# Beginning all 88 cache copies from ScalarE's DMA queue in the convolution stage

## The chip, the cores and the metric

The kernel runs on one core of one Trainium2 chip. The metric is the device time of one execution in microseconds (us). The core has TensorE (PE, matmuls; PEld its weight loads), VectorE (DVE), ScalarE (ACT), GpSimd (POOL) and SyncE (SP). SP and ACT each have a DMA queue of their own into which they put transfers; the transfers of both are carried out by the same 16 DMA engines.

## The reference, cut to what matters

The model is one step of a two-layer decoder for a prompt of 512 tokens and 8 samples of 8 new tokens (576 tokens in all), in float32. Layer 0 is a gated convolution mixer, layer 1 a dilated attention mixer; each ends in a residual and a LayerNorm.

```python
# layer 0
a, gl, z = split(x @ w_in)                  # 1024 -> 3 * 1024
u   = a * sigmoid(gl)
c   = layer_norm(depthwise_conv31(concat(state, u)) + b)
x   = layer_norm(ALPHA * x + (silu(c) * silu(z)) @ w_out)
# layer 1: q, k, v for three windows (128, 512, 2048 rows), z
for g in groups:
    k_ctx = concat(cache[g].k, k)           # samples: cached rows, then the new ones
    out[g] = banded_attention(q, k_ctx, v_ctx)
    kept[g] = last rows of concat(cache[g], new rows)
x   = layer_norm(ALPHA * x + (merge(out) * silu(z)) @ w_out)
```

The step also returns the updated caches: for each of 8 samples and each window, the old rows without the 8 oldest, and then the 8 new ones. The old rows pass from input to output unchanged. They are the copies of this case: pure DRAM-to-DRAM moves, on whose data no computation waits.

## The kernel before, in words

Activations lie with channels on the 128 partitions, in 8 chunks of 128 channels. A weight *unit* is a block of 1024 rows by 128 columns (128 partitions of 4,096 bytes, 512 KB). Each unit passes through five hands. SP loads it into one of four `landing` slots (`load_unit`, L275 to L278). ACT rounds it into `w_hi` (`split_hi`, L784 to L790, two buffers). POOL makes the rest, `w_lo`. PE multiplies it in 48 matmuls (`unit`, L417, with the matmuls at L426 and L427), and ACT or DVE takes the result out of PSUM. SP may load unit n + 4 once POOL has split unit n (`w_split`), and ACT may split unit n + 2 once PE is done with unit n (`proj_done`).

The stages in order:

1. **Convolution**, 8 chunks `j` of three units each (gate, value, z). ACT takes the sigmoid of the gate unit (L833), DVE multiplies it into the value unit (`value`, L1082) to give `u_in`, and DVE, ACT and POOL share the 31 taps of the depthwise convolution (L1103 is DVE's tap line, L821 and L825 are ACT's). PE starts chunk j + 1 when `u_in` of chunk j is there. SP stores two small pieces of `u_in` a chunk (`store_u`, L288 to L293: 128 rows each).
2. **LayerNorm and output projection**, 8 units. ACT waits until all sixteen `store_u` transfers have landed (L844) and then makes the mean (L794).
3. **Attention**, four head groups of 20 units each; the loop is `group` on each engine. In groups 1 to 3 SP also streams 52 tiles of cached keys and values for the group before (`ring`, five slots, L353), and stores the new keys and values (L364).
4. **Tail**: the cached tiles of the last group, the second output projection and LayerNorm.

The program of each engine is written out by hand; an engine executes it strictly in order, and a wait holds everything behind it on that engine. This holds for SP's transfers as well: a load that has to wait for its slot holds the copies written behind it.

The cache is copied in 88 pieces by `copy_rows`: per sample, eight pieces of the 2048-row window (2,040 KB each), two of the 512-row window (2,016 KB each) and one of the 128-row window (960 KB). A piece is cut into `COPY_RUNS` equal contiguous runs: 32 runs of 65,280 or 64,512 bytes, or 16 of 61,440. Before, all of them stand in SP's program, spread between the loads: 16 in the convolution chunks, 8 right behind them (L329), 8 between the loads of the output projection, 6 more at L337, and 50 in the attention groups. The semaphore `copied` is waited for only at SP's very end (L406).

Of the kernel before, what the change touches and what calls it, by code (L numbers as in the profile page):

```python
# [29 lines left out]
D = 1024  # L30
KC = D // P
SEQ = 512
NB = 8
NQ = 8
# [23 lines left out]
U_CH = len(KINDS)  # L58
# [27 lines left out]
COPY_ROWS = (120, 252, 255)  # L86
COPY_RUNS = (16, 32, 32)
# [9 lines left out]
def build(nc, d, o):  # L97
    with ExitStack() as ctx:
# [3 lines left out]
        def sem(name):  # L102
            return ctx.enter_context(nc.semaphore(name))
# [151 lines left out]
        copied = sem("copied")  # L255
# [17 lines left out]
        @block.sync  # L273
        def _(sp):
            def load_unit(n, slot):  # L275
                sp.wait_ge(w_split, n + 1)
                sp.dma_start(landing[:, slot, :], d["w_units"][bass.ds(n, 1)].rearrange("a p m -> (a p) m"))\
                    .then_inc(w_landed[slot], 16)  # L278

            def copy_rows(g, b, piece):  # L280

                n = COPY_ROWS[g] * 2 * D
                src = d[f"cache{g}"][bass.ds(b, 1), (piece * n + NQ * 2 * D):(piece * n + NQ * 2 * D + n)]
                dst = o[f"kept{g}"][bass.ds(b, 1), piece * n:piece * n + n]
                sp.dma_start(dst.rearrange("a (r m) -> (a r) m", r=COPY_RUNS[g]),
                             src.rearrange("a (r m) -> (a r) m", r=COPY_RUNS[g])).then_inc(copied, 16)

            def store_u(j):  # L288

                sp.wait_ge(u_done, 2 * j + 4)  # L290
                sp.wait_ge(state_in, 16)
                sp.dma_start(o["conv_p"][:, j, :], u_in[:, j, SEQ:SEQ + HALO]).then_inc(u_stored, 16)
                sp.dma_start(o["conv_s"][:, j, :], u_in[:, j, US + NQ * NB:UW]).then_inc(u_stored, 16)  # L293


            def load_x(h):
                sp.dma_start(res[:, 2 * h:2 * h + 2, :], d["xT"][:, 2 * h:2 * h + 2, :]).then_inc(x_in[h], 16)

            def load_first(n):
                sp.dma_start(landing[:, n, :], d["w_units"][n]).then_inc(w_landed[n], 16)  # L300

            def load_const(i, dst, name):
                sp.dma_start(dst, d[name]).then_inc(consts_in[i], 16)

            load_first(0)
            for h in range(4):
                load_x(h)
                if h == 1:
                    load_first(1)
            load_const(0, vec[:, :, :], "vec")  # L310
            load_first(2)
            load_first(3)
            sp.wait_ge(made, 6)
            sp.dma_start(u_in[:, :, US:US + HALO * NB], d["state"]).then_inc(state_in, 16)
            for i, (dst, name) in enumerate(((ident[:, :], "ident"), (mask_p[:, :, :], "mask_p"),
                                             (mask_s[:, :, :], "mask_s"), (head_mask[:, :], "head_mask"),
                                             (pick[:, :], "pick"))):
                load_const(i + 1, dst, name)


            for j in range(KC):
                for i in range(3):
                    load_unit(3 * j + i + LAND, (3 * j + i) % LAND)
                    if i < 2:
                        copy_rows(2, j, i)
                if j:
                    store_u(j - 1)
            store_u(KC - 1)
            for b in range(NB):  # L329
                copy_rows(1, b, 0)  # L330

            with sp.Fori(0, 2) as it:
                for m in range(4):
                    load_unit(N_OUT0 + it * 4 + m + LAND, m)
                    copy_rows(2, it * 4 + m, 3)

            for ch in range(2):  # L337
                for piece in (6, 7):
                    copy_rows(2, ch, piece)
                copy_rows(2, KC - 2 + ch, 2)  # L340


            def load_tile(hg, t):


                last = t - RING if t >= RING else t - TILES_HG + (TILES_HG - 1 - t) // RING * RING
                sp.wait_ge(tile_used, RING + hg * TILES_HG + last + 1)
                which, tt = divmod(t, TILES)
                if which == 4:
                    sp.dma_start(ring[:, t % RING, :], d["w_units"][N_OUT1 + tt]).then_inc(tile_in[t % RING], 16)  # L350
                    return
                src = d["k_tiles" if which < 2 else "v_tiles"]
                sp.dma_start(ring[:, t % RING, :],  # L353
                             src[bass.ds((hg * 2 + which % 2) * TILES + tt, 1)].rearrange("a p m -> (a p) m"))\
                    .then_inc(tile_in[t % RING], 16)

            def store_kv(hg, m):

                ch, i = divmod(m, U_CH)
                kind, g = KINDS[i]  # L360
                if kind not in "kv":
                    return
                sp.wait_ge(qkv_out, hg * U_HG + m + 1)
                sp.dma_start(o["kv_new"][bass.ds((hg * 2 + ch) * 6 + g * 2 + "kv".index(kind), 1)]  # L364
                             .rearrange("a p n -> (a p) n"), kT[:, g, :] if kind == "k" else vT[:, g % 2, :])\
                    .then_inc(k_stored[g] if kind == "k" else v_stored[g % 2], 16)

            def load_group(hg, first):

                for m in range(U_HG):  # L370
                    ch, i = divmod(m, U_CH)
                    load_unit(N_IN1 + hg * U_HG + m + LAND, m % LAND)
                    if i:
                        store_kv(hg, m - 1)
                    if not first:
                        for t in range(STEP_AT[m], STEP_AT[m + 1]):
                            load_tile(hg - 1, t)

                    if i == U_CH - 1:
                        copy_rows(0, hg * 2 + ch, 0)  # L380
                        copy_rows(1, hg * 2 + ch, 1)
                    if first and i >= 2:
                        copy_rows(2, i - 2, 4 + ch)
                    if not first and i == U_CH - 1:
                        copy_rows(2, (hg - 1) * 2 + ch, 2)
                    if not first and i >= U_CH - 2:
                        copy_rows(2, hg * 2 + ch, 6 + i - (U_CH - 2))
                    if i == U_CH - 1:
                        store_kv(hg, m)

            load_group(0, True)
            with sp.Fori(1, HG) as hg:
                load_group(hg, False)
            for t in range(TILES_HG + LAND):
                load_tile(HG - 1, t)
                if t in TAIL_LOADS:
                    n = N_OUT1 + LAND + TAIL_LOADS.index(t)
                    load_unit(n, n % LAND)

            for k in range(KC):  # L400
                sp.wait_ge(ln_act, 2 * KC + k + 1)
                sp.dma_start(o["yT"][:, k, NS:NT], res[:, k, NS:NT]).then_inc(y_stored, 16)
            sp.wait_ge(sample_out, SAMPLE_STEPS)
            sp.dma_start(o["yT"][:, :, 0:NS], ys[:, :, :]).then_inc(y_stored, 16)

            sp.wait_ge(copied, 16 * NB * (1 + 2 + 8))  # L406
            for g in range(NG):
                sp.wait_ge(k_stored[g], 16 + 16 * KC)
            sp.wait_ge(v_stored[0], 16 + 16 * 2 * KC)
            sp.wait_ge(v_stored[1], 16 + 16 * KC)  # L410
            sp.wait_ge(u_stored, 16 * 2 * KC)
            sp.wait_ge(y_stored, 16 * (KC + 1))
# [370 lines left out]
        def _(act):  # L783
# [30 lines left out]
            def products(j, ws):  # L814

                for w in ws:
# [6 lines left out]
                    else:  # L823
                        act.wait_ge(tap_added, j * (ACT_TAPS - 1) + w)
                        act.activation(tap_prod[:, w - 1, :], x, ACT.Copy, scale=vec[:, j, w:w + 1]).then_inc(tap_done, 1)  # L825

            for j in range(KC):
                for i in range(3):
                    n = 3 * j + i
                    split_hi(0, 0, 0, n + 2)  # L830
                    if i == 0:
                        act.wait_ge(proj_done, n + 1)
                        act.activation(sg[:, j % 2, :], tok(n % 2), ACT.Sigmoid).then_inc(gate_done, 1)  # L833
                    if i == 2:
                        act.wait_ge(proj_done, n + 1)
                        act.activation(zs[:, j, :], tok(n % 2), ACT.Copy).then_inc(z_done, 1)
                        products(j, range(3))
                    elif j:
                        products(j - 1, range(3, 6) if i == 0 else range(6, ACT_TAPS))
# [731 lines left out]
```

## Time and profile before

| what | value |
|---|---|
| runs of the kernel | 1429.28 us median of 3 (1426.87 to 1437.67) |
| span of the profiled execution | 1427.2 us |
| PE busy | 1227.7 us (86%) |
| DVE busy | 675.7 us (47%) |
| ACT busy | 417.3 us (29%) |
| POOL busy | 437.3 us (31%) |
| moved by DMA | 373.89 MB, mean 262 GB/s |

The profile gives the span of one execution, 1427.2 us from its first instruction to its last; the three timed runs lie around that, their median 2.1 us above it. Busy shares are means over stages with different limits; the stage tells more. MB are millions of bytes, KB are 1,024 bytes.

### The profile page before, as it was taken

The numbers are of one execution on the slowest core, as the hardware profiler recorded it, in microseconds if no ns is written. First come the engines' busy times: TensorE is split into PE (matmuls) and PEld (weight loads), VectorE is DVE, ScalarE is ACT, GpSimd is POOL, SyncE is SP. The second block draws the span as 40 slices with busy tenths as digits, with TensorE's granted clock in tenths as the row PEclk, the third lists the DMA queues.
The fourth block names the chain that finished last, engine by engine and source line by source line (L and its number), as shares of the span: only waits on it lengthen the run. The fifth ranks groups of instructions, "written<-read, shape, count | busy, mean of one in ns | idle before, by whom it ended". The sixth has DMA issues, their size and how long they took to land.

```text
span 1427.2 us, 26411 instructions
## 1 busy us (share of the span) xinstructions
PE 1227.7 (86%) x10716; PEld 1075.4 (75%) x10716; DVE 675.7 (47%) x1471; ACT 417.3 (29%) x633; POOL 437.3 (31%) x205
## 2 busy tenths in 40 slices
PE   7656565745969999999999989999989999997996
PEld 7656565525959989789788879878868978876656
DVE  5999999967571140423420333250160351056234
ACT  4322222433234332412322322232232242142112
POOL 3656565604345313212112112212202212213200
PEclk9878787866989999999999999999999999999997
DMA  9844444395999959966957947957965895797763
GB/s 372 326 166 165 165 165 165 112 327 204 357 334 351 356 183 372 349 225 249 357 189 267 377 152 252 355 204 268 344 233 198 309 323 202 289 337 268 265 242 105
DMA packets 65916, 373.89 MB, mean 262 GB/s; under 512 B 10240, under 2 KB 12672, under 8 KB 62976
## 3 DMA queue, kind: packets, MB, share of 16 engines
q1 hardware_dynamic: 65792, 372.18, 72.3%
q8 instruction: 84, 1.38, 0.4%
q14 instruction: 40, 0.33, 0.1%
HBM read 354.53 MB, written 192.21 MB: 383 GB/s over the span
## 4 chain that ended last, share of the span: by engine, by line
PE 58%; DVE 26%; issue 7%; DMA 5%; ACT 3%; SPq 1%; DVEq 0%; POOL 0%; ACTq 0%
PE pairA L426 11%; PE pairB L426 11%; PE pairA L427 8%; PE pairB L427 8%; DVE res L1103 8%; DVE odd_sum L1103 5%; DMA ring<-k_tiles 4%; PE pairC L547 3%; DVE res L1122 2%; DVE res L1125 2%; PE pairA L711 2%; PE pairB L711 2%; ACT probs L894 1%; PE pairD L501 1%; PE pairC L501 1%
## 5 line engine op out<-in xcount | busy, mean ns | idle before, releaser
L993 POOL TENSOR_TENSOR w_lo<-landing,w_hi 128x1024 fp32r<-128x1024 f32 x120 | 292.3, 2436 | 821.9 <-ACT w_hi L790 821.9
L790 ACT ACTIVATE w_hi<-landing 128x1024 fp32r<-128x1024 f32 x120 | 127.0, 1058 | 612.9 <-PE pairB L427 283.8
L426 PE MATMUL pairA<-act_hi,w_hi 128*128 128x320 f32 x416 | 138.0, 332 | 70.5 <-DVE u_in L1089 38.3
L426 PE MATMUL pairB<-act_hi,w_hi 128*128 128x320 f32 x416 | 135.5, 326 | 43.2 <-DVE u_in L1089 43.2
L426 PEld LDWEIGHTS pairA<-act_hi,w_hi 128*128 128x128 f32 x416 | 81.1, 195 | 80.8 <-issue 67.8
L426 PE MATMUL pairA<-act_lo,w_hi 128*128 128x320 f32 x416 | 133.1, 320 | 0.0
L426 PE MATMUL pairA<-act_hi,w_lo 128*128 128x320 f32 x416 | 132.8, 319 | 0.0
L426 PE MATMUL pairB<-act_hi,w_lo 128*128 128x320 f32 x416 | 131.6, 316 | 0.0
L426 PE MATMUL pairB<-act_lo,w_hi 128*128 128x320 f32 x416 | 131.6, 316 | 0.0
L1306 DVE COPY v_nat<-pairA 128x512 f32<-128x512 f32 x12 | 8.3, 692 | 242.0 <-PE pairA L589 242.0
L427 PE MATMUL pairA<-act_hi,w_hi 128*128 128x256 f32 x416 | 119.9, 288 | 0.0
L427 PE MATMUL pairA<-act_lo,w_hi 128*128 128x256 f32 x416 | 119.8, 288 | 0.0
L1103 DVE SCALAR_TENSOR_TENSOR res<-u_in,vec_sb,res 128x512 f32<-128x512 f32 x88 | 119.7, 1361 | 0.0
L427 PE MATMUL pairA<-act_hi,w_lo 128*128 128x256 f32 x416 | 119.2, 287 | 0.0
L427 PE MATMUL pairB<-act_hi,w_hi 128*128 128x256 f32 x416 | 118.5, 285 | 0.0
L427 PE MATMUL pairB<-act_hi,w_lo 128*128 128x256 f32 x416 | 118.4, 285 | 0.0
L427 PE MATMUL pairB<-act_lo,w_hi 128*128 128x256 f32 x416 | 118.4, 285 | 0.0
L426 PEld LDWEIGHTS pairB<-act_hi,w_hi 128*128 128x128 f32 x416 | 80.0, 192 | 49.8 <-issue 48.9
L1103 DVE SCALAR_TENSOR_TENSOR odd_sum<-u_in,vec_sb,odd_sum 128x512 f32<-128x512 f32 x80 | 90.1, 1127 | 0.0
L894 ACT ACTIVATE probs<-probs,neg_top 128x768 f32<-128x768 f32 x64 | 59.9, 936 | 80.5 <-DVE neg_top L1316 80.5
L427 PEld LDWEIGHTS pairA<-act_hi,w_hi 128*128 128x128 f32 x416 | 82.8, 199 | 0.0
L427 PEld LDWEIGHTS pairA<-act_lo,w_hi 128*128 128x128 f32 x416 | 82.7, 199 | 0.0
(267 smaller groups left out, 2670.1 us busy)
## 6 DMA issues: line engine op xcount, KB each, us to landing
kept<-cache SPq DMA_DIRECT2D x64, 2040.0 KB, 17.2
landing<-w_units SPq DMA_DIRECT2D x120, 512.0 KB, 6.8
ring<-k_tiles SPq DMA_DIRECT2D x104, 512.0 KB, 6.3
ring<-v_tiles SPq DMA_DIRECT2D x104, 512.0 KB, 5.8
kept<-cache SPq DMA_DIRECT2D x16, 2016.0 KB, 17.8
kept<-cache SPq DMA_DIRECT2D x8, 960.0 KB, 7.9
kv_new<-kT SPq DMA_DIRECT2D x24, 288.0 KB, 3.1
kv_new<-vT SPq DMA_DIRECT2D x24, 288.0 KB, 4.6
```

The source lines that it names most:

```text
L426: pe.matmul(tok(s, 0, SPLIT), lhs, x[:, k, 0:SPLIT], start=first, stop=last)
L427: mm = pe.matmul(tok(s, SPLIT, NT), lhs, x[:, k, SPLIT:NT], start=first, stop=last)
L501: mm = pe.matmul(S[32 * b:32 * b + 32, cols], q_row[:, t, ch, b, :, :].rearrange("p h q -> p (h q)"), keys(ch, b), start=first and ch == 0 ...
L547: mm = pe.matmul(C[32 * b:32 * b + 32, 0:2 * P], p_col[:, t, 32 * b:32 * b + 32], ring[:, tt % RING, b * 2 * P:(b + 1) * 2 * P], start=t = ...
L711: mm = pe.matmul(pair[s][:, 0:SEQ], w[:, s, k * P:(k + 1) * P], x[:, k, :], start=k == 0 and q == 0, stop=k == KC - 1 and q == 2)
L790: act.activation(w_hi[:, m % 2, :], landing[:, m % LAND, :], ACT.Copy).then_inc(hi_done, 1)
L894: act.activation(probs[:, u % 2, :], probs[:, u % 2, :], ACT.Exp, scale=-1.0, bias=neg_top[:, u % 2:u % 2 + 1], accum_out=total[:, u % 2:u ...
L993: return pool.tensor_tensor(dst, src, hi.bitcast(F32), ALU.subtract)
L1103: dve.scalar_tensor_tensor(out=acc, in0=x, scalar=vec[:, j, w:w + 1], in1=acc, op0=ALU.mult, op1=ALU.add).then_inc(conv, 1)
L1122: dve.tensor_reduce(res[:, j, 0:NS], prod[:, :, :].rearrange("p w n -> p n w"), mybir.AxisListType.X, ALU.add).then_inc(sconv, 1)
L1125: dve.tensor_scalar(res[:, j, 0:NS], res[:, j, 0:NS], vec[:, j, V_DWB:V_DWB + 1], None, ALU.add)\
L1306: dve.tensor_copy(v_nat[:, g, :, :].rearrange("p c n -> p (c n)"), V[:, 0:512]).then_inc(v_ready, 1)
```

## The change: who begins the copies, and when

`copy_rows` and its nine calls leave SP's program. The same function, with ACT's `dma_start` in place of SP's, is defined in ACT's program, and is called in the convolution stage only. In each of the 24 steps (chunk j, unit i) it comes behind the split of unit n + 2 and ahead of what ACT does for unit n. Steps 0, 1 and 2 of a chunk begin 3, 3 and 5 copies: all eleven pieces of sample j. The sizes, the runs and the destination of each copy stay as they were.

```diff
 # SP
-            def copy_rows(g, b, piece):
-                ...
-                sp.dma_start(dst.rearrange("a (r m) -> (a r) m", r=COPY_RUNS[g]),
-                             src.rearrange("a (r m) -> (a r) m", r=COPY_RUNS[g])).then_inc(copied, 16)
             for j in range(KC):
                 for i in range(3):
                     load_unit(3 * j + i + LAND, (3 * j + i) % LAND)
-                    if i < 2:
-                        copy_rows(2, j, i)
 ...
-            for b in range(NB):
-                copy_rows(1, b, 0)
 ...
                     load_unit(N_OUT0 + it * 4 + m + LAND, m)
-                    copy_rows(2, it * 4 + m, 3)
 ...                                  # and the six at L337, and all those of load_group
 # ACT
+            def copy_rows(g, b, piece):
+                n = COPY_ROWS[g] * 2 * D
+                src = d[f"cache{g}"][b:b + 1, (piece * n + NQ * 2 * D):(piece * n + NQ * 2 * D + n)]
+                dst = o[f"kept{g}"][b:b + 1, piece * n:piece * n + n]
+                act.dma_start(dst.rearrange("a (r m) -> (a r) m", r=COPY_RUNS[g]),
+                              src.rearrange("a (r m) -> (a r) m", r=COPY_RUNS[g])).then_inc(copied, 16)
             for j in range(KC):
                 for i in range(3):
                     n = 3 * j + i
                     split_hi(0, 0, 0, n + 2)
+                    for piece in ((0, 1, 2), (3, 4, 5), (6, 7))[i]:
+                        copy_rows(2, j, piece)
+                    if i == 2:
+                        copy_rows(1, j, 0)
+                        copy_rows(1, j, 1)
+                        copy_rows(0, j, 0)
                     if i == 0:
                         act.wait_ge(proj_done, n + 1)
```

## Rows read from the trace of the kernel before

**Rows 1.** The page: busy time by engine, and the span in 40 slices.
```profile
PE 1227.7 (86%) x10716; PEld 1075.4 (75%) x10716; DVE 675.7 (47%) x1471; ACT 417.3 (29%) x633; POOL 437.3 (31%) x205
...
PE   7656565745969999999999989999989999997996
...
DVE  5999999967571140423420333250160351056234
...
DMA  9844444395999959966957947957965895797763
```
**Rows 2.** Windows: length, busy of PE, PEld, DVE, ACT, POOL, clock, DMA share, GB/s.
```profile
28.00:60.00 32.00, 21.30 (x160) 21.06 (x158) 31.96 (x25) 10.87 (x16) 24.56 (x11) 0.91 0.99 376
134.00:170.00 36.00, 21.65 (x147) 21.43 (x147) 35.93 (x31) 9.57 (x15) 22.06 (x11) 0.78 0.44 164
285.00:325.00 40.00, 15.74 (x42) 9.45 (x40) 29.18 (x28) 11.83 (x17) 3.51 (x1) 0.68 1.03 334
432.00:618.00 186.00, 182.36 (x1390) 167.98 (x1392) 48.57 (x173) 63.64 (x103) 53.84 (x24) 1.00 0.88 321
618.00:844.00 226.00, 216.50 (x2160) 188.57 (x2158) 67.97 (x276) 62.51 (x102) 47.56 (x20) 0.98 0.74 267
844.00:1071.00 227.00, 216.73 (x2153) 188.85 (x2148) 67.98 (x276) 62.12 (x102) 47.53 (x20) 0.98 0.74 266
1071.00:1280.00 209.00, 205.78 (x2092) 178.67 (x2093) 59.52 (x209) 61.05 (x99) 47.58 (x20) 1.00 0.77 276
```
**Rows 3.** PE timeline, 134 to 170 us: its one long wait in that chunk.
```profile
167.33 0.63 PE L426 MATMUL pairB<-act_hi,w_hi 128*128 128x320 f32 x1 [14.35 <-DVE u_in L1089]
```
**Rows 4.** ACT timeline, the splits of one chunk, and the LayerNorm's mean at L794.
```profile
140.28 1.06 ACT L790 ACTIVATE w_hi<-landing 128x1024 fp32r<-128x1024 f32 x1 [5.49 <-PE pairA L427]
...
168.54 0.82 ACT L821 ACTIVATE pool_sum<-u_in,vec_sb 128x512 f32<-128x512 f32 x1 [13.87 <-DVE res L1117]
...
306.49 0.65 ACT L794 ACTIVATE neg_mean<-pairC 128x576 f32<-128x576 f32 x1 [19.41 <-PE pairC L433]
```
**Rows 5.** The page, DMA issues: count, KB each, median us to landing.
```profile
kept<-cache SPq DMA_DIRECT2D x64, 2040.0 KB, 17.2
...
kept<-cache SPq DMA_DIRECT2D x16, 2016.0 KB, 17.8
kept<-cache SPq DMA_DIRECT2D x8, 960.0 KB, 7.9
```
**Rows 6.** DMA in 285 to 325 us (copies alone), then in 82.3 to 87.4 us.
```profile
DMA packets 303, 13.35 MB, mean 334 GB/s; under 512 B 96, under 2 KB 96, under 8 KB 96
...
DMA packets 62, 2.06 MB, mean 404 GB/s; under 512 B 22, under 2 KB 22, under 8 KB 31
```
**Rows 7.** The tile landing, 25 to 288 us: us from a load's issue to landing.
```profile
DMA to landing us min/median/max: 3.4/3.8/55.2
```
**Rows 8.** ACT timeline, 0 to 32 us: the third split.
```profile
17.42 1.06 ACT L790 ACTIVATE w_hi<-landing 128x1024 fp32r<-128x1024 f32 x1 [4.65 <-PE pairA L427]
```
**Rows 9.** SP timeline: eight copies begun together, and two tile loads at 594 us.
```profile
275.50 5.01 SPq L285 DMA_DIRECT2D kept<-cache  x8
...
594.01 4.40 SPq L353 DMA_DIRECT2D ring<-k_tiles  x2
```
**Rows 10.** DMA in 597.5 to 597.9 us: packets by queue, and the transfer then being begun.
```profile
q14 instruction: 1, 0.01, 5.8%
...
ring<-k_tiles SPq DMA_DIRECT2D x1, 512.0 KB, 23.7
```
**Rows 11.** DMA issues in 275 to 285 us: KB each, median us to landing.
```profile
kept<-cache SPq DMA_DIRECT2D x8, 2016.0 KB, 29.0
```
**Rows 12.** Waits of PE, 432 to 1280 us: total, times, longest.
```profile
PE pairA L426 <- issue: 10.8, 2, 5.5
PE pairC L501 <- DMA ring<-k_tiles: 3.4, 4, 1.3
PE pairD L501 <- DMA ring<-k_tiles: 2.7, 3, 1.6
```

More of the change, by code:

```diff
@@ L278, in load_unit @@
                     .then_inc(w_landed[slot], 16)
-            def copy_rows(g, b, piece):
-                n = COPY_ROWS[g] * 2 * D
-                src = d[f"cache{g}"][bass.ds(b, 1), (piece * n + NQ * 2 * D):(piece * n + NQ * 2 * D + n)]
-                dst = o[f"kept{g}"][bass.ds(b, 1), piece * n:piece * n + n]
-                sp.dma_start(dst.rearrange("a (r m) -> (a r) m", r=COPY_RUNS[g]),
-                             src.rearrange("a (r m) -> (a r) m", r=COPY_RUNS[g])).then_inc(copied, 16)
             def store_u(j):
@@ L334, in _ @@
                     load_unit(N_OUT0 + it * 4 + m + LAND, m)
-                    copy_rows(2, it * 4 + m, 3)
[L337 to L340, printed above, removed]
             def load_tile(hg, t):
@@ L377, in load_group @@
                             load_tile(hg - 1, t)
[L379 to L387, printed above, removed]
                     if i == U_CH - 1:
```

## The prediction

> **What bounds the kernel now.** I began with the slices [rows 1]. They show two halves: for the first quarter DVE's digits stand near 9 while PE's stay at 4 to 7; from about 430 us on PE is at 9. The DMA line is the one to dwell on: it reads 4 in much of the convolution stage and 5 to 9 later, so the early stage has free transfer time, which the change wants to fill.
>
> The windows say it by stage [rows 2]. In 134 to 170 us, one convolution chunk, DVE is busy 35.93 of 36 us, ACT 9.57, POOL 22.06, PE 21.65 at a granted clock of 0.78, and DMA 0.44. So a chunk lasts as long as DVE's taps; the period is 35.8 us. PE's timeline agrees: once a chunk it waits 14.35 us for DVE's `u_in` [rows 3]. ACT has holes of 5.49 and 13.87 us among others [rows 4]. In the attention stage PE is the bound: idle 3.6, 9.5, 10.3 and 3.2 us in the four windows from 432 to 1280 us, 26.6 us in all [rows 2].
>
> **The change: the amount.** The copies are 64 of 2,040 KB, 16 of 2,016 and 8 of 960 [rows 5]: 170,496 KB, or 174.6 MB. Eleven a chunk are 21.8 MB. What do the 16 DMA engines move? Three measured rates: 334 GB/s where copies alone stand in a queue (285 to 325 us), 376 where loads stand between them (28 to 60 us) [rows 2], 404 where a single copy runs by itself [rows 6]. I take 355, halfway between the first two, since the changed kernel has both a standing queue of copies and loads between them. At 355 a chunk's copies last 61 us; the chunk lasts 35.8. They don't fit, at 404 (54 us) neither. Begun during the convolution is not finished during it: what matters is who waits for the surplus.
>
> **How loads and copies share an engine.** Before, both stood in one queue, a load behind at most the copy ahead of it. Now two queues are served by the same engines. A copy is 32 packets of 65,280 bytes, two for each engine (13.35 MB in the 207 packets above 512 bytes are 64.5 KB each [rows 6]); a load is 128 packets of 4,096 bytes, eight for each. At 355 GB/s a copy packet holds its engine for 65,280 / 22.2 GB/s = 2.94 us, a load packet 0.18.
>
> No row of the trace before shows two data queues at once. The nearest is a third queue, that of instructions. At 594 us SP needs 4.40 us to begin two tile loads, where it began eight copies in 5.01, and inside that time one instruction packet is served [rows 9, 10], while the tile load being begun needs 23.7 us to land behind copies. So another queue's packet isn't kept behind the whole backlog; it came through in under 4.4 us, less than the 5.9 us for which one copy's two packets hold an engine. I take it that the engines change queue after every packet. Then each of a load's eight packets sits behind one copy packet: 8 x (2.94 + 0.18) = 25 us in place of the 3.8 us median of now [rows 7]. A unit is needed every 35.8 / 3 = 11.9 us.
>
> The Trainium skill has a rule on this ("DMA: Bandwidth & Descriptors", section "Queues, rings and completion order"): each engine goes round the queues at packet granularity and drains a whole packet, typically some 9 to 17 descriptors, before it switches. If a load's share on an engine counts as one such packet, it passes in a single turn, and the sum is that of the first rival below; no row here shows it.
>
> **What then waits.** A chunk puts into SP's queue three loads and two small stores of 128 rows each: 24 + 16 = 40 packets for an engine. ACT's queue has 21 copy packets for it (8 x 2 + 2 x 2 + 1). At one for one the copies run out first, and only then does the rest of the chunk's loads pass freely. The landing slots give a lead of four units, used up in the first two chunks. After that ACT's split waits for the landing, and ACT is in order: behind that split stand the sigmoid, the z copy, the tap products and the next copies. POOL waits for the split, PE for POOL, DVE for PE. The chunk then lasts as long as its transfers: 61 us of copies and 1.7 MB (three loads, 135 KB of stores) in 4.8, 66 us against 35.8. Eight chunks: 8 x 30 = 240 us.
>
> The same by the total, to check: until the stage ends the engines move 174.6 MB, 24 loads (12.6 MB) and stores (1.1 MB), 188.3 MB, 530 us at 355 GB/s. ACT begins its first copies behind the third split, at 18.5 us [rows 8]; I count from 20. So the last copies land at 550 us, and with them the last stores, whose packets alternate with copies too. ACT waits for the stores before L794, now at 306.5 us [rows 4]. That goes to 550: **+244 us**, which I take.
>
> **Bounds of that.** At 404 GB/s 466 us, L794 at 486: +180. At 334, 564 us, L794 at 584: +277.
>
> **The small terms.** Issue: SP begins eight copies in 5.01 us [rows 9], 0.63 each, so eleven cost ACT 6.9 us a chunk, beside 9.57 busy of 36 [rows 2]. The longest run ahead of the sigmoid is three, 1.9 us; PE has 14.35 us of slack there [rows 3]. Zero; if the cover were gone, 55 us in all. SP's queue loses 88 issues in places where it mostly waits: zero. PE's clock will fall with longer idling; its 21.65 us a chunk, even doubled, stay under 66: zero.
>
> The gain: from 550 us on no copy stands ahead of weights or tiles. At most all PE idle time there goes, 26.6 us; at least nothing. Its listed waits for tiles are 3.4 and 2.7 us, while 10.8 is PE's own issue [rows 12], which copies needn't cause. I take 10. What is late next in attention is PE itself. The projection behind L794 is left as it is, since its units come at PE's pace.
>
> **Sum.** 1427.2 + 244 - 10 = 1661 us for an execution like the profiled one; the median of the runs stands 2.1 above its span: **1663 us**. Ends: 1427.2 + 180 - 27 + 2 = 1582, and 1427.2 + 277 + 2 = 1706.
>
> **Rival 1, no loss: a load passes in one turn.** Then a load costs one copy's share, 2 x 2.94 = 5.9 us, its own 1.4, and the rest of the 3.8 us of an undisturbed one [rows 7]: about 10 us, under the 11.9 needed, with four units of lead besides. The chunks stay at 35.8 us, since DVE hides it all; copies drain into the output projection and the first head group until about 600 us, where units are used every 8 to 9 us, four ahead. The gain stays: 1427.2 - 10 + 2 = 1419, from 1402 to 1429. It decides from the point at which a load under copies lands within 12 us. For it: the rule above, and that the trace can't refute it; against it: the instruction packet came sooner than one copy's whole share.
>
> **Rival 2, ACT blocked at issue.** If loads pass as in rival 1, the backlog grows each chunk by 21.8 MB less the 12.7 that 35.8 us move, plus the 1.7 of loads: 10.8 MB, some 5.4 copies, 43 after eight chunks. A queue that holds fewer makes ACT stand at a copy, with sigmoid and split behind it. The trace shows only that eight fit: they were begun within 5.01 us while each needed 29.0 us (median) to land [rows 9, 11]. With room for 20, four to five chunks go at 66 us: 1427.2 + 4 x 30 - 10 + 2 = 1539.
>
> **Between:** engines that take two or more load packets a turn: a load 13 us or less at two, some chunks stretched; 1440 to 1580.
>
> That the copies don't run early, as the change says, is part of the forecast: most of them are begun late, because ACT itself is held.
>
> **Chances.** Forecast 0.71, rival 1 0.17, rival 2 0.06, between 0.06. The predicted time is the forecast's, 1663. Its own range is 1582 to 1706; for 8 in 10 the range reaches down over rival 2 and the cases between, 1440 to 1706, leaving rival 1 out. Over or under 1% (14 us) is about what a measurement tells from no change: rival 1 falls under 1415 in somewhat under half of its cases, so faster 0.07, same 0.10, slower 0.83.
>
> **What would show it.** Right: between 60 and 500 us DMA stands at 0.95 or more; loads land in 20 to 30 us; ACT's splits wait for landings; DVE's share of a chunk falls to about 35.8 of 66; L794 comes near 550 us; then the old pattern with no copies in it. Wrong: loads landing within 12 us and L794 still at 306 (rival 1); ACT standing at `dma_start` lines, chunks 36 us first and 66 later (rival 2); a DMA rate away from 334 to 404 GB/s, which shifts the size of the term alone; attention sped up by more than 27 us.

## The result and the profile after

The changed kernel takes 1695.54 us (median of 4 runs, 1690.37 to 1699.93), the kernel before in the same session 1431.58: ratio 1.1837 [1.1789, 1.1884]. The profiled execution spans 1691.4 us. The forecast was 1663; it names the way the time goes, and its size is 32.5 us short.

The page of the kernel after, to be read against [rows 1], and its queues (packets, MB, share of 16 engines):

```profile
PE   6460413272230459799999999989999999998897
...
DVE  6292422468070375504051340423502425117324
...
DMA  9999999999999602131336537546265274564763
...
q1 hardware_dynamic: 61696, 197.59, 32.9%
q10 hardware_dynamic: 4096, 174.59, 30.2%
```

DMA now stands at 9 for the first third of the span and then falls to between 0 and 7. PE and DVE have both become thin in that third: neither bounds it. q10 is ACT's queue, and 174.59 MB is the amount that the prediction worked out.

Windows of the kernel after (columns as in [rows 2]): two stretches of the convolution, then its end, then two of attention:

```profile
98.00:170.00 72.00, 14.66 (x87) 14.19 (x86) 39.41 (x42) 2.81 (x4) 10.38 (x5) 0.59 0.99 332
170.00:250.00 80.00, 26.06 (x144) 25.36 (x144) 29.10 (x29) 9.14 (x13) 20.71 (x11) 0.63 1.00 340
432.00:580.00 148.00, 35.53 (x144) 27.14 (x144) 38.51 (x35) 22.45 (x32) 31.14 (x17) 0.60 0.99 336
...
890.00:1113.00 223.00, 216.98 (x2176) 189.06 (x2174) 68.19 (x278) 63.47 (x103) 47.59 (x20) 0.99 0.52 187
1113.00:1338.00 225.00, 217.57 (x2172) 189.74 (x2168) 68.04 (x276) 63.16 (x105) 47.61 (x21) 0.98 0.52 185
```

DVE, busy 35.93 of 36 us before, is busy 39.41 of 72 and 29.10 of 80. What is full is DMA, in the last column but one, at 332 to 340 GB/s. In attention the DMA share is 0.52 where it was 0.74, and PE is idle 6.0 and 7.4 us where it was 9.5 and 10.3 [rows 2].

ACT's timeline after, which answers [rows 4] (L762 is the split, L804 the copies, L766 the mean):

```profile
111.37 1.06 ACT L762 ACTIVATE w_hi<-landing 128x1024 fp32r<-128x1024 f32 x1 [14.18 <-DMA landing<-w_units]
111.37 1.80 ACTq L804 DMA_DIRECT2D kept<-cache  x3
...
169.58 1.06 ACT L762 ACTIVATE w_hi<-landing 128x1024 fp32r<-128x1024 f32 x1 [55.02 <-DMA landing<-w_units]
169.58 2.44 ACTq L804 DMA_DIRECT2D kept<-cache  x4
...
580.00 0.65 ACT L766 ACTIVATE neg_mean<-pairC 128x576 f32<-128x576 f32 x1 [22.66 <-DMA conv_s<-u_in]
```

A split waits 55.02 us for its weight unit. The copies behind it are begun in 0.6 us each, so ACT is not held at them. The mean comes at 580.0 us in place of 306.5, released by the last `conv_s` store: **+273.5**. From there to the end are 1111.4 us, before 1120.7: **-9.3**. The two make 1427.2 + 273.5 - 9.3 = 1691.4, the whole span.

The waits of the whole execution after (total, times, longest):

```profile
ACT w_hi L762 <- DMA landing<-w_units: 414.7, 17, 55.0
...
DVE u_in L1073 <- ACT sg L819: 169.7, 3, 65.4
```

The landing of the weight units after, in 60 to 480 us, to be read against [rows 7]:

```profile
DMA to landing us min/median/max: 24.7/101.5/149.6
```

And the packets of the two data queues in 285 to 325 us, where both had work standing:

```profile
q10 hardware_dynamic: 312, 13.16, 97.1%
q1 hardware_dynamic: 311, 0.51, 4.5%
```

This is the row that the trace before could not have. In 40 us the engines served 312 packets of ACT's queue and 311 of SP's: one for one. By size they are far apart: 203 of the first carry 61,440 to 65,280 bytes, and none of the second more than 4,096. The other 109 packets of ACT's queue have 4 bytes: each transfer adds one of these on each of the 16 engines (4,096 packets are 2,688 of data and 88 x 16). Equal counts alone would also fit equal batches. But where one packet's record starts at the end of another's, on the same engine as far as the times tell, the queue changes at 598 of 603 such places of this window: the turns are single packets.

### The profile page after: what moved, and what is told of

It is laid out like the page before. It is cut to its first block, busy times and chain, and to the rows that moved or that the text cites. A ratio compares the mean times of both kernels' runs of the same rounds, so it can differ in the third digit from the quotient of the medians.

```text
span 1691.4 us, 26291 instructions
## 1 busy us (share of the span) xinstructions
PE 1239.5 (73%) x10716; PEld 1086.9 (64%) x10716; DVE 637.6 (38%) x1471; ACT 418.6 (25%) x633; POOL 428.0 (25%) x205
## 3 DMA queue, kind: packets, MB, share of 16 engines
q10 hardware_dynamic: 4096, 174.59, 30.2%
q8 instruction: 84, 1.38, 0.3%
## 4 chain that ended last, share of the span: by engine, by line
PE 49%; another core or an unknown queue 18%; DMA 11%; issue 8%; DVE 6%; ACT 3%; POOL 2%; SPq 1%; ACTq 1%; DVEq 0%; POOLq 0%
PE pairB L398 9%; PE pairA L398 9%; DMA landing<-w_units 7%; PE pairB L399 7%; PE pairA L399 7%; DMA ring<-k_tiles 3%; PE pairC L519 3%; PE pairA L683 1%; PE pairB L683 1%; ACT probs L880 1%; PE pairD L473 1%; ACTq L804 1%; PE pairC L473 1%; PE pairD L549 1%
## 5 line engine op out<-in xcount | busy, mean ns | idle before, releaser
L762 ACT ACTIVATE w_hi<-landing 128x1024 fp32r<-128x1024 f32 x120 | 126.9, 1057 | 937.1 <-DMA landing<-w_units 414.7
L398 PEld LDWEIGHTS pairA<-act_hi,w_hi 128*128 128x128 f32 x416 | 83.5, 201 | 216.3 <-POOL w_lo L979 190.6
L1089 DVE SCALAR_TENSOR_TENSOR res<-u_in,vec_sb,res 128x512 f32<-128x512 f32 x88 | 87.1, 990 | 0.0
L399 PEld LDWEIGHTS pairA<-act_hi,w_hi 128*128 128x128 f32 x416 | 85.2, 205 | 0.0
L399 PEld LDWEIGHTS pairA<-act_lo,w_hi 128*128 128x128 f32 x416 | 84.6, 203 | 0.0
L399 PEld LDWEIGHTS pairA<-act_hi,w_lo 128*128 128x128 f32 x416 | 84.4, 203 | 0.0
L398 PEld LDWEIGHTS pairA<-act_lo,w_hi 128*128 128x128 f32 x416 | 83.5, 201 | 0.0
```

The lines of the kernel that those rows point to most:

```text
L398: pe.matmul(tok(s, 0, SPLIT), lhs, x[:, k, 0:SPLIT], start=first, stop=last)
L399: mm = pe.matmul(tok(s, SPLIT, NT), lhs, x[:, k, SPLIT:NT], start=first, stop=last)
L762: act.activation(w_hi[:, m % 2, :], landing[:, m % LAND, :], ACT.Copy).then_inc(hi_done, 1)
L1089: dve.scalar_tensor_tensor(out=acc, in0=x, scalar=vec[:, j, w:w + 1], in1=acc, op0=ALU.mult, op1=ALU.add).then_inc(conv, 1)
```

## The experiments

"Mean" is always the start of the first LayerNorm's mean, the end of the stage that grew. "Spacing" is that of `u_in` of successive chunks.

| run | copies in the convolution | packet, bytes | load lands, min / median us | mean, us | ratio to before |
|---|---|---|---|---|---|
| before | 16, SP | 65,280 | 3.4 / 4.0 | 306.5 | 1 |
| after | 88, ACT | 65,280 | 24.7 / 101.5 | 580.0 | 1.1837 |
| e2 | 88, SP, among the loads | 65,280 | 70.5 / 71.6 | 569.9 | 1.1825 |
| e7 | 88, ACT | 32,640 | 46.7 / 68.4 | 518.4 | 1.1383 |
| e5 | 88, ACT | 16,320 | 11.7 / 12.6 | 550.7 | 1.1687 |
| e6 | 88, ACT | 4,080 | 7.7 / 8.9 | 625.6 | 1.2147 |
| e8 | 88, SP; loads by ACT | 16,320 | 14.4 / 27.0 | 303.3 | 1.0172 |
| e9 | 88, SP; loads by ACT | 65,280 | 36.4 / 77.5 | 633.6 | 1.2243 |
| e11 | 58, SP; loads by ACT | 16,320 | 14.1 / 26.8 | 298.3 | 0.9929 |

Landings are from 60 to 480 us, those of e8, e9 and e11 from 60 to 280 us.

### e1: smaller runs, as written

```diff
-COPY_RUNS = (16, 32, 32)
+COPY_RUNS = (64, 128, 128)
```

> The changed kernel with every copy cut into four times as many runs (16,320 bytes in place of 65,280; COPY_RUNS 64, 128, 128). Same bytes, same places, same queue. Turn theory (the engines change queue after each packet, and a copy packet is 16 times as long as a load's): a copy packet now holds its engine 0.77 us (16,320 bytes at 337 GB/s over 16 engines), a load lands in 8 x (0.77 + 0.18) = 7.6 us plus the 2 to 3 us of an empty queue, SP's 40 packets of a chunk need 38 us against a chunk of 35.8; L766 falls from 580 us to 310 to 330, and the time is 1430 to 1460 us. Amount theory (21.8 MB of copies a chunk make the chunk last 61 us or more, however they are cut): unchanged, 1680 to 1710. Full-queue theory (four times as many packets fill ACT's queue, and ACT stands at its dma_start lines): 1500 to 1600, with long dma_start lines on ACT.

1688.22 us, 1.1847 [1.1804, 1.1891], mean at 571.1 us. It tells nothing of packet size, for the edit did not change it. It does tell how far two executions with the same packets lie apart: 9 us at the mean. ACT's queue in e1:

```profile
q10 hardware_dynamic: 4096, 174.59, 29.9%
```

The same 4,096 packets as in the kernel after. Runs that are neighbours in memory on both sides became one packet again. The later runs cut with an order in which neighbours are not successive.

### e2: the same copies at the same steps, from SP's queue

```diff
 # SP, behind load_unit of each step
+                    for piece in ((0, 1, 2), (3, 4, 5), (6, 7))[i]:
+                        copy_rows(2, j, piece)
+                    if i == 2:
+                        copy_rows(1, j, 0); copy_rows(1, j, 1); copy_rows(0, j, 0)
 # and none from ACT
```

> The changed kernel with its eleven copies a chunk begun at the same steps (3, 3, 5), but by SP, behind the load of that step: one queue for loads and copies. Turn theory: a load in one queue stands behind all copies begun before it, three to five of them, 18 to 30 us, so the chunk is as long as its transfers again: 1660 to 1720 us. Second-queue theory (the harm comes from two queues sharing the engines, not from how many copies stand ahead of a load): 1420 to 1440 us.

1684.78 us, 1.1825 [1.1782, 1.1868]. The spacing is an even 68.3 us (114.8, 182.6, 250.8, 319.3, 387.7). The mean in e2:

```profile
569.94 0.65 ACT L780 ACTIVATE neg_mean<-pairC 128x576 f32<-128x576 f32 x1 [50.62 <-DMA conv_s<-u_in]
```

So the loss doesn't need a second queue. In one queue a load stands behind the copies begun before it, and SP itself is held when the queue is full (three copies from 89.40 us on took 19.51 us to begin); in two queues a load stands behind one copy packet for each of its own. At eleven copies a chunk both stretch the stage by much the same, 263 and 274 us. A chunk's 23.5 MB in 68.3 us are 344 GB/s.

### e3: no copies at all

The 88 copies and SP's wait for them are left out: `kept0` to `kept2` stay unwritten.

```diff
-            (all calls of copy_rows)
-            sp.wait_ge(copied, 16 * NB * (1 + 2 + 8))
```

> The changed kernel without the copies (kept0 to kept2 are left unwritten, and the wait for them goes). It bounds what any placing of the copies can gain. Turn theory: the convolution stage runs at DVE's 35.8 us a chunk, the mean at 306 us, and what follows it takes the 1111 us of the changed kernel: 1416 to 1422 us. If copies had slowed the stages behind the mean by more than the 9 us by which the changed kernel is faster there: under 1410.

1422.76 us, 0.9966 [0.9945, 0.9988]. The mean in e3:

```profile
306.91 0.65 ACT L765 ACTIVATE neg_mean<-pairC 128x576 f32<-128x576 f32 x1 [19.43 <-PE pairC L404]
```

It stands where it stood before, 306.5, and the time is 1 us above the range expected. All that the copies cost the kernel before is some 4 us (before in the same session: 1426.66), behind the mean: that was the room for a better placing as such. (e11 came out below this, by something else.)

### e4: only the 16 copies of the convolution to ACT

```diff
 # SP, in the convolution
-                    if i < 2:
-                        copy_rows(2, j, i)
 # ACT, behind split_hi(0, 0, 0, n + 2)
+                    if i < 2:
+                        copy_rows(2, j, i)
```

> The kernel before with only the 16 copies of its convolution chunks (pieces 0 and 1) begun by ACT, at the place of the change; the other 72 stay in SP's program. Turn theory: four copy packets an engine in a chunk, each load is late by at most 4 x 2.9 = 12 us, inside DVE's 35.8 us and the lead of four units: 1425 to 1440 us, no difference from before. Second-queue theory, or a cost of ACT's dma_start itself: 1450 us or more.

1434.55 us, 1.0059 [1.0038, 1.008], mean at 313.6. Two copies a chunk fit: the spacing is 35.8 us from the third chunk on, and loads land in 3.4 / 6.1 us (min / median). The 7 us are lost in one place, between `u_in` at 53.5 and at 101.7 us (before 58.9 and 94.6). The window 53 to 101 us of e4, columns as in [rows 2]:

```profile
53.00:101.00 48.00, 26.21 (x195) 25.74 (x193) 47.55 (x27) 13.13 (x18) 38.09 (x20) 0.81 0.54 189
L1111 DVE SCALAR_TENSOR_TENSOR res<-u_in,vec_sb,res 128x512 f32<-128x512 f32 x11 | 20.7, 1878 | 0.0
```

and of the kernel before:

```profile
53.00:101.00 48.00, 26.52 (x166) 26.30 (x167) 47.90 (x42) 11.39 (x16) 30.22 (x16) 0.72 0.62 235
L1103 DVE SCALAR_TENSOR_TENSOR res<-u_in,vec_sb,res 128x512 f32<-128x512 f32 x16 | 22.2, 1389 | 0.0
```

DVE is busy all the time with only 27 instructions, and POOL 38.09 us; in the same window before it was 42 instructions and 30.22 us. One tap takes 1878 ns in the mean where it took 1389. So in this window it is not transfers that are late, but DVE that is slower beside POOL. e10 and e12 lose the same 7 us there; the last section shows what starts it.

### e5, e6, e7: packets really cut, everything else as changed

```diff
-                act.dma_start(dst.rearrange("a (r m) -> (a r) m", r=COPY_RUNS[g]),
-                              src.rearrange("a (r m) -> (a r) m", r=COPY_RUNS[g])).then_inc(copied, 16)
+                cut = lambda x: x.rearrange("a (c r m) -> (a r) c m", c=4, r=COPY_RUNS[g])   # e6: c=16, e7: c=2
+                act.dma_start(cut(dst), cut(src)).then_inc(copied, 16)
```

> The changed kernel with every copy really cut into packets of a quarter (16,320 bytes): the pieces of a run are taken in an order in which no two neighbours are contiguous, so they can't be put together again. Bytes, places and queue unchanged. Turn theory (the engines change queue after each packet): a copy packet holds its engine 0.77 us, SP's 40 packets of a chunk pass in 40 x (0.77 + 0.18) = 38 us against DVE's 35.8, so the mean comes at 315 to 340 us in place of 580 and the time is 1435 to 1465 us. Amount theory (a chunk lasts as long as the bytes begun in it): 1680 to 1700, as before. Full-queue theory: ACT stands at its dma_start lines, 1500 to 1600.

1669.69 us, 1.1687 [1.165, 1.1724]. Packets of ACT's queue in e5:

```profile
q10 hardware_dynamic: 12160, 174.59, 30.8%
```

The landing of the units in e5, 60 to 480 us:

```profile
DMA to landing us min/median/max: 11.7/12.6/34.2
```

And what ACT waited for in e5, 25 to 550 us:

```profile
ACT zs L822 <- issue: 208.1, 8, 33.6
ACT tap_prod L797 <- issue: 122.3, 7, 25.3
ACT sg L819 <- issue: 90.5, 7, 20.3
ACT w_hi L762 <- DMA landing<-w_units: 20.2, 2, 18.2
```

The loads now come in 12.6 us, near what eight turns behind quarter packets make: 8 x (0.74 + 0.18) = 7.3, and the 2.4 that an undisturbed load of 3.8 has beside its own eight packets, 9.7 in all. Yet the stage is nearly as long. "Issue" is now what ACT waits for, 421 us in these three rows. (The 88 copies took 479 us to begin, 52 in the kernel after.) ACT's timeline in e5 (L805 begins the copies) shows at what:

```profile
83.71 28.30 ACTq L805 DMA_DIRECT2D kept<-cache  x4
...
121.51 1.06 ACT L762 ACTIVATE w_hi<-landing 128x1024 fp32r<-128x1024 f32 x1 [0.85 <-PE pairB L399]
121.53 20.35 ACTq L805 DMA_DIRECT2D kept<-cache  x2
```

Four copies take 28.30 us to begin, where three took 1.80 after. The split at 121.51 hardly waited, its load was there; but behind it ACT stands at its own copies, and the z copy, the sigmoid and the taps stand with it. That is rival 2's mechanism, with loads quick as in rival 1.

> The same with packets of a sixteenth (4,080 bytes), as long as those of a load. Turn theory: 40 x (0.19 + 0.18) = 15 us of turns a chunk, hidden by DVE; the mean at 306 to 312 us, the copies drain until about 600 us behind it, 1420 to 1440 us. Amount theory: 1680 to 1700. Full-queue theory: 33 packets an engine for each copy and some 40 copies standing are over 1,000 packets; ACT stands at its dma_start lines, 1500 us or more.

e6: 1736.28 us, 1.2147 [1.2116, 1.2178]. The units land in 8.9 us, and ACT stands at copies still longer (244.1 us ahead of the z copies alone). The rate is 317 GB/s from 100 to 500 us, lower than with larger packets (337 in e5).

> The same with packets of a half (32,640 bytes). Turn theory: SP's 40 packets take 40 x (1.55 + 0.18) = 69 us of turns a chunk, as long as the copies themselves (42 packets, 65 us), so nearly nothing is won: 1620 to 1700 us. It is the third point on the line: the step should lie between the half and the quarter. Amount theory: 1680 to 1700.

e7: 1626.81 us, 1.1383 [1.1356, 1.141], the best of the three: ACT begins to stand at copies only from 237 us on, and until then the loads' turns hold the chunks. Counted from beginnings and landings, the issuer stands when 10 to 11 copies are out in e5 (9 packets of each on an engine), 16 to 17 in e7 (5), 4 to 5 in e6 (33), and in e9 below, with whole packets, 25 (3): 75 to 165 packets an engine. In the kernel after, the most that stood were 16 copies of 3 packets, 48, and it never blocked. A single limit in packets doesn't fit all four; what exactly fills up stays open.

### e8, e9: the queues exchanged

SP begins nothing but copies; ACT begins the loads up to the first head group, and the stores of `u_in` and of that group's keys and values.

```diff
 # SP, convolution: instead of the loads and store_u
+                for piece in range(8):
+                    copy_rows(2, j, piece)
+                copy_rows(1, j, 0); copy_rows(1, j, 1); copy_rows(0, j, 0)
 # ACT
                     split_hi(0, 0, 0, n + 2)
+                    load_unit(n + LAND)        # waits for w_split, n + 1
 ...                                            # store_u(j) where ACT has waited for u_done
```

> SP begins nothing but the 88 copies, cut to 16,320-byte packets, from the first chunk on; ACT begins the loads (up to those of the first head group) and the small stores. If a load's own delay is 8 turns behind copy packets, and a full queue holds up only its issuer, a chunk of 40 packets of loads and stores needs 40 x (0.74 + 0.18) = 37 us against 35.8: u_in every 36 to 38 us, loads landing in 10 to 14 us, the mean of the first LayerNorm at 307 to 330 us, the copies' last landing near 540 us, in the attention stage, and the end at 1415 to 1450. If it is the amount alone that holds the stage, whoever begins what, u_in comes every 60 to 75 us, the mean at 530 to 580, the end at 1650 to 1690.

1455.0 us, 1.0172 [1.0137, 1.0208]. This is the run that separates amount from turns. The DMA slices of e8:

```profile
DMA  9999999999999999746626635725734734736763
```

Its packets in 150 to 190 us (q1 has SP's copies, q10 ACT's loads and stores):

```profile
q1 hardware_dynamic: 856, 12.15, 86.4%
q10 hardware_dynamic: 854, 1.79, 13.4%
```

Its mean, on ACT's timeline:

```profile
303.34 0.65 ACT L762 ACTIVATE neg_mean<-pairC 128x576 f32<-128x576 f32 x1 [12.74 <-DMA conv_s<-u_in]
```

And its window of 470 to 510 us, in the first head group:

```profile
470.00:510.00 40.00, 28.25 (x162) 26.22 (x161) 4.37 (x12) 10.17 (x16) 9.47 (x4) 0.79 1.00 355
```

All 88 copies are begun as fast as SP's queue takes them, from the first chunk on, DMA is at 9 for 16 slices, and the mean comes at 303.3 us: before the 307 to 330 expected, and 277 earlier than after, with the same bytes to move. (The last copies pass only at 614 us, later than the 540 expected, beside the loads of the next stages.) Packets alternate one for one again, but a turn now costs a quarter. And the full queue holds up SP, which has nothing else to do. Loads took 27 us rather than the 10 to 14 expected; two or three of them and the stores stand in ACT's queue together. The convolution could bear that. The first head group couldn't: in 470 to 510 us PE is busy 28.25 of 40, because ACT begins a load only two units ahead and there a unit is due every 9 us; from 433 to 660 us ACT's splits waited 83.6 us for landings. From the first `qT` to that of the next group are 223.7 us, before 181.5; this is where e8 loses its 25 us, and more.

> The same exchange of queues with the copies left whole, in 65,280-byte packets. By the turns, 40 packets a chunk behind 2.94 us each are 125 us a chunk, more than the 61 us for which a chunk's copies last, and now SP begins copies without being held by the chunks, so the backlog never runs out: u_in every 100 to 125 us until the copies are all moved, near 540 us, loads landing in 25 us or more; then the old period of 36 us for the chunks that are left (four or so): mean at 620 to 720 us, end at 1730 to 1840, worse than the changed kernel. By the amount alone: as the changed kernel, mean 570 to 590, end 1690. If a load passes in one turn: as the run with cut copies, 1415 to 1450.

1750.05 us, 1.2243 [1.2198, 1.2287], the spacing 94.5 to 98.3 us from the second chunk to the sixth. Its mean:

```profile
633.64 0.65 ACT L762 ACTIVATE neg_mean<-pairC 128x576 f32<-128x576 f32 x1 [19.62 <-PE pairC L401]
```

Its packets in 150 to 190 us, and SP's copies up to 103 us:

```profile
q1 hardware_dynamic: 307, 12.97, 97.1%
q10 hardware_dynamic: 305, 0.42, 3.8%
...
13.33 89.49 SPq L286 DMA_DIRECT2D kept<-cache  x37
```

With whole packets the exchange is worse than the change itself, as the turns say. The chunks no longer hold back the copies: SP had begun 37 by 103 us, and from 29 us on some 25 of them stood in its queue, which was then full. So there is nearly always a copy packet for a load's packet to wait for. Between e8 and e9 nothing differs but the size of the packets, and the mean moves by 330 us. If a load passed in one turn, e9 would have looked like e8.

### e10, e11, e12: what a version that fits is worth

```diff
 # e10: ACT, behind split_hi, packets of 16,320 bytes; the other 56 copies by SP as before
+                    copy_rows(2, j, i) if i < 2 else (copy_rows(2, j, 3), copy_rows(1, j, 0))
 # e11: as e8, but SP begins 58 copies there; 30 stay in head groups 1 to 3, uncut,
 #      and the loads and stores of the head groups are SP's, as before
 # e12: loads and store_u by ACT as in e11; the copies where they were before
 #      (those ahead of the head groups cut to 16,320 bytes)
```

> Four copies a chunk instead of eleven from ACT's queue, cut to 16,320-byte packets (32 copies: those that stood in the convolution, behind it and in the output projection); the other 56 are begun by SP where the kernel before begins them, uncut. A chunk carries 8.2 MB of copies and 1.7 of loads and stores, 29 us at 340 GB/s against 35.8, so nothing is carried over: u_in every 35.8 us, loads landing in 6 to 13 us, mean at 306 to 316 us. Gain behind it: no copy stands in the output projection, at most 5 us (what the kernel without copies wins). End 1422 to 1437, ratio 0.996 to 1.006. If ACT is held at the copies, or two queues cost by themselves, the mean lies beyond 320 us.

e10: 1434.66 us, 1.0029 [1.0009, 1.0049], mean at 313.4. Four copies a chunk fit (spacing 35.8 us from the third chunk on, loads 6.8 / 12.1 us); the loss is the same 7 us as in e4.

> The exchange of queues with 58 copies instead of 88: SP begins the copies that the kernel before begins up to the end of its first head group (58, cut to 16,320-byte packets) from the first chunk on; ACT begins the loads of the convolution and of the output projection and the small stores; the loads of the head groups are SP's again, four ahead, and the other 30 copies stay in the groups 1 to 3, uncut. The 58 carry about 116 MB, with loads 133 MB, 385 us at 345 GB/s from 20 us on: the last lands near 405 us, before the first head group. If the loss of 27 us in the run with 88 lies in copies that meet the loads of the first group with ACT's shorter lead, it is gone: mean at 303 to 306 us, the first group again 181 us long, end at 1418 to 1430, ratio 0.993 to 1.002 (at the very best what the kernel without copies reached, 0.9966). If two queues cost by themselves, the ratio stays at 1.01 to 1.02.

e11: 1417.85 us, 0.9929 [0.991, 0.9947], the one version faster than the kernel before, by 0.7%. The mean of e11:

```profile
298.27 0.65 ACT L775 ACTIVATE neg_mean<-pairC 128x576 f32<-128x576 f32 x1 [10.92 <-DMA conv_s<-u_in]
```

The window of one of its chunks:

```profile
157.30:191.90 34.60, 23.52 (x144) 22.83 (x144) 34.53 (x30) 9.36 (x13) 23.40 (x11) 0.80 1.00 356
```

DVE is full as before, but its chunk lasts 34.6 us instead of 35.8, with copies streaming all the while. Of the 10.3 us between the two spans, 8.2 are gained ahead of the mean and 2.1 behind it.

> Control for the run with 58 copies, which was faster than the kernel before (0.9929, mean at 298.3 us, chunks 34.6 us apart in place of 35.8): ACT begins the loads of the convolution and of the output projection and the small stores, exactly as there, but the copies stay where the kernel before begins them (those up to the output projection cut to 16,320-byte packets, two a chunk). If the gain comes from who begins the loads, and when, the chunks are 34.6 us apart here too, mean at 296 to 300, ratio 0.991 to 0.996. If it comes from the splits being later because loads land 27 us late behind standing copies, so that POOL's work meets DVE's elsewhere, loads here land in 4 to 13 us, the chunks stay at 35.8 us and the mean at 304 to 308; the ratio is 0.998 to 1.003.

e12: 1432.55 us, 1.001 [0.9986, 1.0034]. Its loads land, in 60 to 280 us:

```profile
DMA to landing us min/median/max: 3.3/3.6/14.3
```

Its mean:

```profile
313.08 0.65 ACT L783 ACTIVATE neg_mean<-pairC 128x576 f32<-128x576 f32 x1 [19.54 <-PE pairC L422]
```

Here the loads are ACT's as well, but land in 3.6 us, and the spacing is 35.8: so it isn't who begins the loads that shortens DVE's chunk in e11. What fits is that late landings move POOL's splits to other places of DVE's chunk; the mean at 313.1 rather than the 304 to 308 expected is the 7 us of e4 once more.

## Why the prediction came out as it did

**The bound and the amount: right.** 174.59 MB, DMA at 0.99 to 1.00 from 98 to 580 us, DVE idle for about half.

**The rate: the mis-sized term.** "I take 355, halfway between the first two." Measured: 188.3 MB from 20 us to the last store, 579 us, are 337 GB/s; the windows above say 332 to 340. The row to take was the lower end, 334 GB/s, where copies alone stood in the queue [rows 2]: loads and stores are only 7% of the bytes here, where the loads were 28% in the row of 376. A whole copy packet also took 2.69 us in that row and 3.06 after; why is not shown. 530 us became 559, and **+244 became +273.5** (+264.6 in e1, with the same packets). This is nearly the whole error; the rest is 0.7 us less gain, and the distance of the median to the profiled span (4.1 us, taken as 2.1).

**Queue change after every packet: right, and now a row.** 312 to 311 after, 856 to 854 in e8, where a copy's packets are 16 and 4 times those of a load. The prediction had only one instruction packet to go by. It left out the packet of 4 bytes that each transfer adds on an engine, so a third of a copy's turns cost next to nothing. The Trainium skill's rule ("DMA: Bandwidth & Descriptors", section "Queues, rings and completion order"), by which an engine drains some 9 to 17 descriptors before it changes queue, would have let a load pass in one turn, if a load's share counts as one such packet. If a packet of the profile is one descriptor, these runs disagree with it: the queue changed after one at 598 of 603 places, and from 60 us on no load of eight passed in one turn (minimum 24.7 us after, 36.4 in e9, against rival 1's 10).

**A load of 25 us: right only for a load alone.** The quickest took 24.7 us; the median 101.5. The step left out that SP begins three loads and two stores close together, and that each then also stands behind the others in its own queue. "Loads land in 20 to 30 us" was therefore a wrong sign to look for, though the time of the stage didn't hang on it.

**ACT held by the landing, all else behind ACT: right.** ACT's splits waited 414.7 us for landings, DVE 169.7 for the sigmoid behind them.

**"The chunk lasts as long as its transfers": right in the mean, not chunk by chunk.** `u_in` came at 23.8, 75.2, 112.1, 192.0, 286.5, 354.0, 397.6 and 468.4 us: 37 to 95 us apart, 63.5 in the mean, where 66 was said. "The copies run out first" came true only twice, at 60 to 64 and at 336 to 344 us, where copies filled under 30% of the engines' time; the chunks that followed were the short ones, 37 and 44 us, and the others took 51 to 95. e2, with one queue, shows the even form.

**Amount and turns, told apart.** The prediction let both point to the same 550 us. They are two conditions. e2 has the amount without turns and takes the same time; e8 has the same amount and smaller turns, and loses nothing in this stage. So the amount says how long the transfers last, and it costs time only if something needed soon must wait for a large part of it: behind it in one queue (e2), by turns with large packets (after, e9), or behind the issuer of a full queue (e5 and e6, and e7 from 237 us on).

**Issue cost zero, rival 2 at 0.06.** In the kernel after, both are right: 0.6 us a copy, and nobody stands at a `dma_start`. But the cover was thin. With packets cut to a quarter the very mechanism of rival 2 takes the stage over and holds ACT for 421 us. e9, with whole packets, shows the room that rival 2 asked for: some 25 copies. **Gain behind the mean:** 10 was said, 9.3 measured, with some luck: in the five runs in which no copy is left behind the mean (after, e1, e2, e3, e9) the rest lasts 1111 to 1116 us, a gain of 4 to 10. **The clock:** it fell to 0.59 to 0.63 in the windows, and cost nothing, since PE was busy 14.66 of 72 us.

**Rival 1** fell with the landings and the change of queue at every packet. Its time was within reach, though: e8's stage ends where rival 1 put it, once the packets are small and the copies have an issuer to themselves.

## What to carry to other kernels

Transfers on which nobody waits are not free when they are begun early: ask how many bytes stand between a load that is needed soon and its turn, in the same queue and, packet by packet, in the other one. Before moving bulk transfers onto the queue of a computing engine, count what can stand in it, for that engine's own work stops when it is full; give bulk to an engine with nothing else to do, in small packets (here 16,320 bytes), and no more than the stage can move. And take the transfer rate from the row whose mix of traffic is nearest to the new one, not from a mean of rows.

## What the runs showed of the hardware

- Two queues with work share the DMA engines packet by packet, whatever the sizes (312 to 311 after, 856 to 854 in e8, 307 to 305 in e9; 598 changes at 603 places).
- Neighbouring runs of a transfer are joined into packets of up to 65,280 bytes here (e1: 4,096 packets after a cut into four). Cut so that successive runs aren't neighbours, they stay apart (e5: 12,160).
- From 100 to 500 us, with copies between DRAM and DRAM standing and loads beside them, the engines moved 337 to 347 GB/s with packets of 16,320 to 65,280 bytes (after, e5, e7, e8, e9), and 317 with 4,080 (e6).
- An issuer stood at its next copy when 75 to 165 packets an engine were out in its queue (e5, e6, e7, e9).
- DVE and POOL slow each other. DVE's timeline of the kernel before, its step of 128 x 64 elements at L1125, then POOL's of the same time:

```profile
180.96 3.62 DVE L1125 TENSOR_SCALAR res<-res,vec_sb 128x64 f32<-128x64 f32 x1
...
181.00 3.53 POOL L1034 TENSOR_TENSOR prod<-u_in,vec_sb 128x1984 f32<-128x1984 f32 x1 [0.67 <-DVE res L1122]
```

  and the same step, in the kernel after where POOL doesn't run beside it, and in e11, where a shorter instruction of POOL ends beside it:

```profile
209.60 0.25 DVE L1111 TENSOR_SCALAR res<-res,vec_sb 128x64 f32<-128x64 f32 x1
```

```profile
171.90 1.38 DVE L1120 TENSOR_SCALAR res<-res,vec_sb 128x64 f32<-128x64 f32 x1
```

  The small step lasts until POOL's is over: 3.62, 0.25 and 1.38 us for the same work. The other way round, a POOL split that begins within an unbroken run of DVE's taps lasts until the run is over. In e12 such taps, 0.74 us each, run up to 41.49 us; the split begun at 30.91 takes 12.78 us (the longest below) where one takes 2.4, and DVE then waits for PE, which waited for that split:

```profile
L996 POOL TENSOR_TENSOR w_lo<-landing,w_hi x6: 2368/2407/12783, 18.1 to 61.0; 128x1024 fp32r<-128x1024 f32 x6
...
52.87 0.22 DVE L1090 TENSOR_TENSOR u_in<-pairA,sg 128x64 f32<-128x64 f32 x1 [11.38 <-PE pairA L416]
```

  The Trainium skill says so too ("SBUF — State Buffer", section "Who interferes with whom"): the two share a pair of ports by an exclusive lock. e4 and e10 have the same, with splits of 7.74 and 5.87 us. In the kernel before, POOL's splits came in between the taps there. So where POOL's work meets DVE's changes the length of DVE's chunk, by -1.2 us in e11 and by +7 us once in e4, e10 and e12. Late landings can shift that: in e4 and e10 the split waited 10 and 12 us for its load. They need not: in e12 it waited for none. That late landings are the cause of e11's gain fits its rows, and e12 excludes the loads' new issuer; it was not tried by itself.
